# Prefetched expert weights in quarters, shifted tensors, and throwaway matmuls in the middle expert steps

### What does this kernel compute?

```python
def hierarchical_moe(h, w_group_router, w_expert_router, w_gate, w_up, w_down):
    ...
    def expert_block(args):
        xblk, e = args
        return (jax.nn.silu(xblk @ w_gate[e]) * (xblk @ w_up[e])) @ w_down[e]
    ...

def reference(x, ...):
    for l in range(DEPTH):                      # DEPTH = 1
        h = rmsnorm(x, mix_norm_g[l])
        proj = h @ w_in[l]                      # 2048 x 10240
        ...                                     # stick-breaking and differential attention
        merged = (jax.nn.sigmoid(g_sb) * (o_sb @ w_branch_sb[l])
                  + jax.nn.sigmoid(g_da) * (o_da @ w_branch_diff[l]))
        x = x + merged @ w_out[l]
        h2 = rmsnorm(x, ffn_norm_g[l])
        x = x + hierarchical_moe(h2, w_group_router[l], w_expert_router[l], w_gate[l], w_up[l], w_down[l])
    return rmsnorm(x, final_norm_g)
```

### What was edited?

1. `gain` moves behind the small tensors, and an unused tensor of 32 words is put ahead of it, so `arena` and all behind it lie 128 bytes further on, and `gain` some 7 KB.
2. In the first step `spare` is loaded in four quarters and the first half of `extra` in two, each issued when the pieces that used its part of the operand are done. Before, the half of `extra` was issued ahead of chunk 7 and `spare` behind it.
3. The first pass turns the blocks 1 to 3 of x one piece earlier.
4. In every middle step TensorE runs 26 throwaway matmuls in the second and fourth group (i = 1 and 3), between the wait for the group's third chunk and that for its fourth.
5. In the last step ScalarE sums the squares of the first 1024 columns for both token blocks (before, VectorE did the second block), and copies the last quarter of y ahead of the squares of columns 1024 to 1536.

```diff
--- before.py
+++ after.py
@@ -143,7 +143,6 @@
         return ctx.enter_context(nc.semaphore(name))
 
     cst = sb("cst", [P, C_N])
-    gain = sb("gain", [P, D])
     gE = sb("gE", [P, KC])
     wr = sb("wr", [P, KC, RC])
     g16 = sb("g16", [KC, 2, P])
@@ -153,6 +152,8 @@
     count16 = sb("count16", [P, 2, P], BF16)
     took16 = sb("took16", [P, TB, E], BF16)
     cell = sb("cell", [P, 64])
+    gap = sb("gap", [P, 32])
+    gain = sb("gain", [P, D])
     with nc.sbuf_tensor("before_sums", [P, DRING * SLOT + 6 * 2048 + 6016], F32) as _:
         with nc.sbuf_tensor("sums_split", [P, 1024], F32R) as arena_r:
             pass
@@ -344,9 +345,9 @@
         if first and j == EXTRA + 2:
             eng.wait_ge(s_tenth, 16)
         if first and j == EXTRA:
-            eng.wait_ge(extra_landed, 32)
+            eng.wait_ge(extra_landed, 48)
         elif first and j == EXTRA + 1:
-            eng.wait_ge(spare_landed, 16)
+            eng.wait_ge(spare_landed, 64)
         elif first and j in LATE:
             eng.wait_ge(quarters[j - LATE[0]], 64)
         else:
@@ -437,17 +438,32 @@
         def load_quad(it, final=False):
             q, first = it % NQ, isinstance(it, int)
 
-            def load_extra(k):
-
-                rows = slice(8 + 4 * k, 12 + 4 * k)
-                sp.dma_start(extra[k], w_gate_q[0, :, 0, rows, :].rearrange("p c f -> p (c f)")).then_inc(
+            def freed(pieces):
+
+                sp.wait_ge(s_pu, G_D + PT + AHEAD + pieces)
+
+            def load_spare(r):
+
+                freed(20 + 4 * r)
+                sp.dma_start(spare[:, r * 1024:(r + 1) * 1024],
+                             w_gate_q[0, :, 1, 8 + 2 * r:10 + 2 * r, :].rearrange("p c f -> p (c f)")).then_inc(
+                                 spare_landed, 16)
+
+            def load_extra(r):
+
+                freed(28 + 4 * r)
+                sp.dma_start(extra[0][:, r * 1024:(r + 1) * 1024],
+                             w_gate_q[0, :, 0, 8 + 2 * r:10 + 2 * r, :].rearrange("p c f -> p (c f)")).then_inc(
+                                 extra_landed, 16)
+
+            if first:
+                sp.dma_start(extra[1], w_gate_q[0, :, 0, 12:16, :].rearrange("p c f -> p (c f)")).then_inc(
                     extra_landed, 16)
-
-            if first:
-                load_extra(1)
             for j in range(QCH):
-                if first and j == EXTRA:
+                if first and j in (EXTRA, EXTRA + 1):
                     continue
+                if first and j == 4:
+                    load_spare(0)
                 if first and j == EXTRA + 2:
 
                     sp.wait_ge(s_kc0, 1)
@@ -467,8 +483,8 @@
                 elif j < LATE[0]:
                     sp.wait_ge(s_wl, G_D + PT + 8 * (j - 1))
                 if first and j == 7:
-                    sp.wait_ge(s_pu, G_D + 2 * PT + AHEAD)
-                    load_extra(0)
+                    load_spare(3)
+                    load_extra(1)
                 i, e = j // 4, j % 4
                 w, k0 = (w_gate_q, w_up_q)[i % 2], i // 2 * 8
                 s = mslot(it, j)
@@ -484,6 +500,11 @@
                 elif first and j in LATE:
                     for r in range(4):
                         if j == 5:
+                            if r == 1:
+                                load_spare(1)
+                            if r == 3:
+                                load_spare(2)
+                                load_extra(0)
                             sp.wait_ge(s_wl, G_D + 2 * PT - 8 + 2 * (r + 1))
                         elif j == 6:
                             sp.wait_ge(s_pu, G_D + 2 * PT + r + 1)
@@ -492,9 +513,6 @@
                         sp.dma_start(ring[s][:, r * 1024:(r + 1) * 1024],
                                      w[0, :, e, 2 * r:2 * r + 2, :].rearrange("p c f -> p (c f)")).then_inc(
                                          quarters[j - LATE[0]], 16)
-                elif first and j == EXTRA + 1:
-                    sp.dma_start(spare, w[0, :, e, k0:k0 + 8, :].rearrange("p c f -> p (c f)")).then_inc(
-                        spare_landed, 16)
                 else:
                     if j < 16:
                         src = w[bass.ds(q, 1), :, e, k0:k0 + 8, :].rearrange("q p c f -> p (q c f)")
@@ -636,11 +654,9 @@
                 pe.wait_ge(s_xl, 1)
             elif c % 4 == 0:
                 pe.wait_ge(s_xl, c // 4 + 1)
-            if c == 3:
+            if c == 2:
                 turn_x(1)
-            if c in (5, 6):
-                turn_x(c - 3)
-            if c % 8 in (4, 5) and 8 <= c < 24:
+            if c % 8 in (4, 5) and c < 24:
                 turn_x(2 * (c // 8) + c % 8 - 2)
             if c == 26:
                 pe.wait_ge(s_small, 16 * 8)
@@ -939,6 +955,10 @@
                 else:
                     for e in range(QUAD):
                         mlanded(pe, it, 4 * i + e)
+                        if e == 2 and i in (1, 3) and not isinstance(it, int) and not final:
+                            pe.wait_ge(s_yd, 2 * it + 1)
+                            pe.wait_ge(s_ya, 2 * it + 1)
+                            keep_busy(26)
                 for c in range(8):
                     if isinstance(it, int) and i == 0:
                         if c == 2:
@@ -1584,14 +1604,14 @@
                     cols = slice(n * 512, (n + 1) * 512)
                     dve.tensor_tensor(acc[:, m, cols], before[:, m, cols], ps[:, 2 + m, :], ALU.add).then_inc(s_add, 1)
 
-                if final and n > 0:
-                    if n == 1:
-                        take_y(2)
+                if final and n == 1:
+                    take_y(2)
+                if final and n > 1:
                     if n == 3:
                         dve.wait_ge(s_fss, 1)
                         mean_of(0)
                     dve.wait_ge(s_add, 8 * it + (4 + 2 * n + 2))
-                    squares_1(*((slice(0, 1024), ssA), (slice(1024, 1536), ssC), (slice(1536, 2048), ssB))[n - 1])
+                    squares_1(*((slice(1024, 1536), ssC), (slice(1536, 2048), ssB))[n - 2])
 
         step(0)
         last = dve.value_load(steps_i[0:1, 1:2], min_val=NQ - 1, max_val=NQ * (T // SLOTS) - 1)
@@ -1878,11 +1898,13 @@
             act.copy(yS[:, 512:1024], ps[:, 5, :]).then_inc(s_ya, 1)
             act.preload_act_table_set(LN_EXP)
             act.wait_ge(s_add, 8 * it + 8)
-            act.activation(outS[:, 0, 1024:], acc[:, 0, 0:1024], ACT.Square, accum_out=ssA[:, 0:1])
+            for m in range(TB):
+                act.activation((outS[:, 0, 1024:], xgJ[:, 1, :])[m], acc[:, m, 0:1024], ACT.Square,
+                               accum_out=ssA[:, m:m + 1])
+            act.wait_ge(s_used, it * QCH + (MRING + 24))
+            act.copy(yS[:, 1536:2048], ps[:, 7, :]).then_inc(s_ya, 1)
             act.wait_ge(s_add, 8 * it + 10)
             act.activation(xgJ[:, 0, 0:512], acc[:, 0, 1024:1536], ACT.Square, accum_out=ssC[:, 0:1])
-            act.wait_ge(s_used, it * QCH + (MRING + 24))
-            act.copy(yS[:, 1536:2048], ps[:, 7, :]).then_inc(s_ya, 1)
 
         step(0)
         act.wait_ge(s_steps, 3)
@@ -1891,7 +1913,7 @@
             step(it)
         step(last, final=True)
         act.wait_ge(s_add, last * 8 + 11)
-        act.activation(xgJ[:, 1, 0:512], acc[:, 0, 1536:], ACT.Square, accum_out=ssB[:, 0:1]).then_inc(s_fss, 1)
+        act.activation(xgJ[:, 0, 512:], acc[:, 0, 1536:], ACT.Square, accum_out=ssB[:, 0:1]).then_inc(s_fss, 1)
 
         def start_root(m):
 
```

### Where does the old version spend its time?

The page is one execution under the profiler, slowest core; times in us unless marked ns, Lnnn a source line. Parts: engine busy times, 40 slices in busy tenths (PEclk is TensorE's granted clock), DMA queues, the critical chain, the costliest instruction groups (busy, mean ns, idle before and its releaser), DMA issues.

```text
span 1611.5 us, 18671 instructions
## 1 busy us (share of the span) xinstructions
PE 1280.4 (79%) x7090; PEld 818.0 (51%) x7090; DVE 541.6 (34%) x1030; ACT 420.1 (26%) x803; POOL 37.2 (2%) x62
## 2 busy tenths in 40 slices
PE   9999999999999999998647647647648648558556
PEld 7888888877877888755114114114115114114112
DVE  5655568776767675430200200200200100101003
ACT  5544445656566555410000000000000000000002
POOL 2000001010100000000000000000000000000001
PEclk9999999999999999999879879779879879878879
DMA  9745545444434656799999999999999999999997
GB/s 331 261 176 199 209 168 197 157 156 156 150 138 166 232 199 229 299 424 427 427 428 427 429 429 424 430 428 428 429 429 426 429 429 428 428 429 427 427 428 278
DMA packets 78204, 528.11 MB, mean 328 GB/s; under 512 B 4704, under 2 KB 5440, under 8 KB 54480
## 3 DMA queue, kind: packets, MB, share of 16 engines
q1 hardware_dynamic: 77504, 524.89, 80.1%
q0 software_dynamic: 656, 2.61, 0.5%
HBM read 525.39 MB, written 2.10 MB: 327 GB/s over the span
## 4 chain that ended last, share of the span: by engine, by line
PE 56%; DMA 38%; SPq 2%; DVE 2%; issue 1%; ACT 1%; DVEq 0%; ACTq 0%
DMA arena<-in_w_up 25%; DMA arena<-in_w_down 13%; PE ps L601 12%; PE ps L603 12%; PE ps L602 12%; PE ps L965 9%; PE ps L1017 4%; SPq L505 1%; PE ps L912 1%; SPq L511 1%; PE ps L591 0%; PE ps L874 0%; PE ps L900 0%; DVE split L1101 0%; PE ps L817 0%
## 5 line engine op out<-in xcount | busy, mean ns | idle before, releaser
L965 PE MATMUL ps<-arena,late 128*32 128x512 f32 x1776 | 272.4, 697 | 161.3 <-DMA arena<-in_w_up 160.6
L1101 DVE TENSOR_TENSOR split<-arena,split 128x512 fp32r<-128x512 f32 x448 | 307.1, 694 | 226.7 <-ACT split L1642 224.5
L601 PE MATMUL ps<-split 128*128 128x512 f32 x896 | 357.6, 399 | 3.3 <-ACT arena L1738 1.9
L603 PE MATMUL ps<-split 128*128 128x512 f32 x896 | 349.8, 390 | 0.0
L602 PE MATMUL ps<-split 128*128 128x512 f32 x896 | 349.1, 390 | 0.0
L1642 ACT CAST split<-arena 128x512 fp32r<-128x512 f32 x448 | 274.7, 622 | 269.5 <-PE ps L603 264.4
L965 PEld LDWEIGHTS ps<-arena,late 128*32 128x32 f32 x1776 | 69.8, 126 | 269.0 <-issue 177.9
L965 PE MATMUL ps<-late 128*32 128x512 f32 x264 | 128.9, 660 | 87.6 <-DMA arena<-in_w_gate 87.6
L601 PEld LDWEIGHTS ps<-split 128*128 128x128 f32 x896 | 168.4, 188 | 37.9 <-ACT arena L1738 2.4
L603 PEld LDWEIGHTS ps<-split 128*128 128x128 f32 x896 | 168.2, 188 | 36.0
L602 PEld LDWEIGHTS ps<-split 128*128 128x128 f32 x896 | 168.6, 188 | 32.2
(11 more groups left out here) (270 smaller groups left out, 644.2 us busy)
## 6 DMA issues: line engine op xcount, KB each, us to landing
arena<-in_w_up SPq DMA_DIRECT2D x61, 2048.0 KB, 19.9
arena<-in_w_down SPq DMA_DIRECT2D x52, 2048.0 KB, 23.6
arena<-in_w_gate SPq DMA_DIRECT2D x46, 2048.0 KB, 21.5
arena<-in_w_in SPq DMA_DIRECT2D x38, 2048.0 KB, 7.8
late<-in_w_gate SPq DMA_DIRECT2D x15, 2048.0 KB, 14.4
arena<-in_w_out SPq DMA_DIRECT2D x8, 2048.0 KB, 8.1
late<-in_w_down SPq DMA_DIRECT2D x8, 2048.0 KB, 15.5
arena<-in_w_branch_sb SPq DMA_DIRECT2D x4, 2048.0 KB, 7.8
```

Of the source, the lines that this page charges most:

```text
L601: pe.matmul(o, xH[:, kc, cols], wH[b], start=start, stop=False)
L603: mm = pe.matmul(o, xH[:, kc, cols], wL[b], start=False, stop=stop)
L965: mm = pe.matmul(ps[SLOTS * e:SLOTS * e + SLOTS, up, :], xgT[:, kc, SLOTS * e:SLOTS * e + SLOTS], expert_words(it, i, e, c), start=(kc == ...
L1101: dve.tensor_tensor(wL[b], piece_of_ring(c), wH[b].bitcast(F32), ALU.subtract).then_inc(s_wl, 1)
```

### How fast was the old version?

| what | us |
|---|---|
| median of 3 runs (1613.06 to 1614.27) | 1614.25 |
| the profiled execution, its own time | 1613.33 |
| its span in the profile | 1611.5 |
| TensorE busy | 1280.4 (79%) |
| VectorE busy | 541.6 (34%) |
| ScalarE busy | 420.1 (26%) |

### What did the forecast say?

The prediction took TensorE as the bound up to about 690 us, then the weight stream to the last landing. Its terms, -3.7 - 1.0 - 0.3 = -5.0 us, gave 1609.2 us, range 1606.0 to 1613.0.

### What happened to the run time?

New time over old: 0.9947, so faster.

The changed kernel takes 1606.18 us (median of 5 runs, 1605.24 to 1606.91) against 1614.27 us of the kernel before (5 runs, 1613.06 to 1616.13): a ratio of 0.9947, 95% interval 0.9932 to 0.9962. That is 8.1 us less where 5.0 us were forecast, and more than half of it came from a part that the prediction had counted as nothing.

What follows compares the result with a forecast made beforehand.

Steps and rivals of the forecast that it cites:

- The shifted addresses: The later on-chip start addresses of the tensors: counted as nothing in the forecast sum.
- The prefetch: First step, before 690 us: loading the spare chunk in quarters fills idle transfer time, and the stream keeps the lead; 3.7 us.
- a rival, at 1613 us: After the prefetch, the stream gives its lead back, and the time stays at 1613 us; no separate chance given.
- The start: First pass: transposes one piece earlier take away most of a 1.6 us wait for the second x block; about 1.0 us.
- The end: Last step: ScalarE's last copy of y no longer stands behind a square; 0.3 us with the semaphore's delay.
- The throwaway matmuls: Middle steps: 26 matmuls cost 2.8 us a group, less than the 4.9 us of the next chunk's landing; counted as nothing.

### Why was the prediction wrong in its size and in its causes?

The main cause of the 8.1 us is the place where the weights land. The change moves `arena` and `late` by 128 bytes, from 128 bytes past a multiple of 256 onto one, and the weight stream, which bounds the kernel from about 690 us on, goes from 428 to 431 GB/s in the middle steps and from 386 to 408 GB/s in the last loads. That shift alone, put into the kernel before, took it from 1613.9 to 1607.3 us; the changed kernel with the tensors 128 bytes off again took 1611.9 us, against 1606.2 us. Two more places of the same tensors fit: 256 bytes past a multiple of 512 the changed kernel took 1604.6 us, 32 bytes past one 1613.6 us. The rate accounts for the size: the stream moved 0.7% more in the same 700 us (301.79 against 299.55 MB), which over the 873 us from 716 us to the down product of the last step is, as an estimate, 6.5 us, and that stretch became 6.3 us shorter. The direction of the forecast (faster) held, and one step made it too small while two others made it too large:

- **The shifted addresses, counted as nothing.** This is the step that failed first of all: a term was put at nothing without a reason, as the prediction read 424 to 430 GB/s in the slices as a stream at its limit. The 128 bytes were worth 6.6 us alone and 5.7 us when taken out of the changed kernel, more than the whole sum of 5.0 us either way. The packets, below this list, show it as a cost for each row.
- **The prefetch, forecast at 3.7 us, kept almost nothing.** The prediction had the quarters of `spare` fill idle transfer time before 690 us, and the stream keep that lead. The first half was right in kind: from 640 to 690 us the stream moved 337 in place of 317 GB/s, 1.0 MB, where 3.7 us at 428 GB/s would be 1.6 MB. The second step that failed is that the stream would keep the lead because 16 us of backlog stood at 716 us. That backlog comes from issues at 697 to 705 us, which wait for TensorE to use the first chunks; ahead of them the queue now ran dry, and from 690 to 716 us the stream moved 392 in place of 424 GB/s, 0.8 MB less. With the old prefetch put back into the changed kernel it took 1607.0 us, 0.8 us more, which is not clear of the noise, and the chunk issued at 716 us landed at 731.5 us against 732.4 us. The prediction had named this outcome as a rival, at 1613 us.
- **The start, forecast at 1.0 us, gave nothing that shows.** The wait of 1.6 us for the x block was removed, but the earlier transposes then wait for the columns of x themselves (1.2 us), TensorE is busy for 16.07 us of the first 20 us in both kernels, and it reaches the same place in the last dense tile at 668.55 us, where it had been 668.38 us. The runs scatter there by about a microsecond (668.1 us in the changed kernel with the tensors 128 bytes off again, 669.5 us in the kernel before with the shift alone), so a part of a microsecond stays open.
- **The end, forecast at 0.3 us, was right in kind and about half of what came.** From the resumption of the last step's down product to the end of the span it is 21.6 us; it was 22.3 us before, and 22.1 us in the kernel before with the shift alone. So 0.5 to 0.7 us go to the two changes there, the 1,024 columns of squares taken off VectorE and the last copy put ahead of the squares; no run took them out again.
- **The throwaway matmuls, forecast at nothing, were worth nothing, though their price was wrong.** Without them the changed kernel took 1605.7 us. They lift the granted clock from 0.83 to 0.85 between 800 and 1500 us and shorten the expert matmuls from 710 to 636 ns, and TensorE then waits for its chunks all the same. A group was priced at 2.8 us, less than the 4.9 us of a chunk, from a row at a granted clock of 1.00; in the middle steps, behind 4.7 to 7.7 us of idle time, a group took 4.3 to 5.7 us (5.5 us in one at a granted clock of 0.52, close to the lower of its two levels), seven of the twelve longer than a chunk. The 64 real matmuls behind a group were quicker, 7.0 to 7.2 us against 8.5 to 9.9 us without the groups, so part of the higher price came back.

One reading was off without weight in the sum: TensorE was called 100% busy up to about 690 us, and from 680 to 690 us it was busy for 8.80 us of 10.

The transfers of the kernel before, first from 800 to 1500 us and then from 1576 to 1584 us (packets, MB; of a queue also the time of its packets as a share of 16 engines):

```profile
DMA packets 20569, 299.55 MB, mean 428 GB/s; under 512 B 2286, under 2 KB 2286, under 8 KB 2286
...
q1 hardware_dynamic: 20564, 299.48, 100.6%
```

```profile
DMA packets 1548, 3.09 MB, mean 386 GB/s; under 512 B 47, under 2 KB 47, under 8 KB 1547
...
q1 hardware_dynamic: 1547, 3.07, 104.2%
```

The same two stretches of the changed kernel:

```profile
DMA packets 20723, 301.79 MB, mean 431 GB/s; under 512 B 2303, under 2 KB 2303, under 8 KB 2303
...
q1 hardware_dynamic: 20717, 301.70, 100.7%
```

```profile
DMA packets 1641, 3.26 MB, mean 408 GB/s; under 512 B 49, under 2 KB 49, under 8 KB 1641
...
q1 hardware_dynamic: 1641, 3.26, 104.8%
```

In the long stretch the rows have 16 KB. The engines' time, 16 x 700 us x 1.006, over the 18,278 packets that aren't small is 616 ns a row before; after, with 1.007 and 18,414, it is 612 ns, 4 ns less. In the last loads the rows have 2 KB, and 16 x 8 us x 1.042 over the 1,500 packets that aren't small is 88.9 ns a row before and, with 1.048 and 1,592, 84.3 ns after, 4.6 ns less. A cost that is nearly the same for rows eight times as long is one for each row, so it weighs 0.7% on the long rows and some 5% on the short ones.

On this cause, the Trainium skill, "DMA: Bandwidth & Descriptors", section "How a descriptor splits into AXI transactions", says of transactions that read that each must start on a multiple of 256 bytes, and that a descriptor which doesn't start on one begins at the boundary below, with bytes that are fetched and not used. The runs agree on the boundary, here for rows that are written: 256 bytes past a multiple of 512 the stream ran at 431 GB/s, 128 and 32 bytes past one at 428. They agree less with that section's count of wasted 32-byte beats: by it an estimate for 32 bytes off is one wasted beat at the start where 128 bytes off has four, but the two moved 387 and 388 GB/s in the last loads. That an extra transaction is what costs the 4 ns is argued from this, not shown; the runs show the boundary, and a cost for each row that is the same at these two offsets.

### What carries over to other kernels?

Where a kernel is bound by its loads, look at the start address in on-chip memory of every row that they write: a multiple of 256 bytes cost one line here and was worth 6.6 us of 1614, and a small tensor declared ahead of the large ones is enough to lose it. A steady rate on the page isn't a proof of the limit; a second layout of the same loads can show that it isn't one. A load that is moved ahead is worth only what is still there at the next place where the queue waits for the compute engine: follow the lead to the first such issue before it goes into a sum. And a filler on an engine is priced at the granted clock of the place where it will run: 26 matmuls put at 2.8 us took 4.3 to 5.7 us here.

### What did the runs show of the hardware?

- A load into rows that start off a multiple of 256 bytes costs some 4 ns more a row on its DMA engine, whether the row has 16 KB (616 against 612 ns) or 2 KB (88.9 against 84.3 ns). 32 and 128 bytes off ran alike (428 GB/s on the long rows, 387 and 388 GB/s on the short ones).
- The loads into rows of 16 KB that start on such a multiple held 431 GB/s for 700 us on one core, with the time of their packets at 100.7% of the 16 DMA engines'.
